# Key weights ahead of the last chunk, two gates per decay, and transposes that fill gaps, in a fused adaLN, RG-LRU and sparse attention block

## The chip, the cores and the metric

The kernel runs as one program on the 8 cores of one Trainium2 chip. Each core owns 64 of the 512 tokens and repeats the work on all tokens that its own need. The time is device microseconds of the slowest core; a span is what a core takes from its first to its last instruction. TensorE is called PE, VectorE DVE, ScalarE ACT, GpSimd POOL and SyncE SP.

## The reference

One layer, batch 1, 512 tokens, width 1024, all in float32:

```python
mod = silu(c) @ w_ada + b_ada                       # shift, scale, gate
h = rms_norm(x, norm_g) * (1 + scale) + shift
x_lru, z_lru, q, k_cmp, v_cmp, k_slc, v_slc, k_win, v_win, gate_logits, z_nsa = split(h @ w_in)
xc = causal_depthwise_conv(x_lru, conv_w, conv_b)   # 4 taps
r, i = sigmoid(xc @ w_rg_a + b_a), sigmoid(xc @ w_rg_x + b_x)    # 8 blocks of 64
a = exp(-8 * r * softplus(-lam)); u = sqrt(1 - a * a) * (i * xc)
h_lru = scan(a * h + u)
y_lru = rms_norm(h_lru, g_out_lru) * silu(z_lru)
# keys and queries rms-normalised; compressed keys through a gelu MLP; compressed,
# selected and window branches with ALiBi, mixed by sigmoid(gate_logits)
y_nsa = rms_norm(o_nsa, g_out_nsa) * silu(z_nsa)
out = x + gate * (concat(y_lru, y_nsa) @ w_out)
```

With 512 tokens the selected branch sees all 8 blocks and the window all tokens, so both are causal attention with keys of their own.

## The kernel before

Each engine has its own program, written out by hand in order (`sync_program`, `pool_program`, `act_program`, `dve_program`, `pe_program`); they meet through semaphores. All large transfers stand in one queue, SP's, and land in the order in which SP issues them.

**Head.** x comes in four tiles of 128 tokens. ACT squares them, DVE forms reciprocals, tiles 0 and 1 are scaled by DVE (L648), tiles 2 and 3 by ACT in halves of 512 columns (`x_scale`, L357). PE transposes 128x128 blocks of x (`turn_x`, L961); chunks 0 to 3 of x in front of the first layer, chunks 4 to 7 in between (`turn_late`).

**First layer.** The input width is cut into KC = 8 chunks of 128. For chunk k the two parts of w_ada (`ada`, 2 x 512 KB, four slots) are reduced against silu(c) by DVE (`modulate`, L656), which gives shift and scale of that chunk as columns. ACT forms h in two copies (`h_parts`: h_hi at L384, h_f at L387), DVE the rest h_lo (`h_low`, L678). The weights w_a[k] (384 KB, x_lru and the compressed branch's columns, six blocks of 128) are split in a_hi (ACT's `a_high`, L374; in chunks 0 and 7 DVE's, L704) and a_lo (DVE, L673). PE then does 18 products of 128x128 by 128x512 per chunk (L981): a_hi h_hi, a_lo h_hi, a_hi h_lo.

**Keys and values.** w_kv comes in two parts of 1 MB (`kv_raw`), split by ACT (`kv_half`, L407) and DVE (`kv_low_part`, L728). For each of four token tiles, `kv_high` does 16 products (L1027, L1028; h_lo and h_hi with kv_hi, over eight chunks) and `kv_low` 8 (L1035). Tiles 0 and 1 use PSUM banks 6 and 7, which the transposes of x used before, and tiles 2 and 3 banks 0 and 1, which hold x_lru before.

**Gates and decay.** ACT copies x_lru out of PSUM (`lru_out`, `newest_tap`), DVE does the three other taps (`conv`, L744). `gates_of(ct)` (L1049, four channel tiles) multiplies with the block diagonal weights into banks 2 and 3; it waits until ACT has read the gates of the tile before (`rg_tanh`). ACT's `rg_act(ct)` is three tanh (L442, L445), its `decay(ct)` exp, tanh and square (L450 to L453). `tile_out(t)` is ACT's square and copy of one token tile of keys and values (L435, L436). Then come q (`q_project`, L1058), z, the first layer of the compression (`hidden`, L1082), the transposes of the normalised keys (L1108; DVE's kn at L824), scores, and the end, in which DVE and ACT set the pace.

The order of PE around the change is, before: chunk 0 ... chunk 7, key tiles 0 and 1 in full, gates 0, kv_high(2), gates 1, kv_low(2), part of kv_high(3), gates 2, the rest of it, gates 3, kv_low(3). SP issues ada and w_a of all eight chunks, then kv_raw, q_w and the rest; two waits ahead of kv_raw are for the squares of x, whose space it takes, and for the first matmul.

## Time and profile before

| | us |
|---|---|
| median of 3 runs | 133.06 (132.63 to 134.07) |
| the profiled execution | 133.43 |
| its span, slowest core (core 1) | 131.6 |
| spans of the other cores | 129.4 to 130.5 |
| PE busy on core 1 | 116.7 (89%) |
| DVE busy | 109.0 (83%) |
| ACT busy | 89.2 (68%) |
| transfers | 36.06 MB, 274 GB/s in the mean |

The profile page is of one execution on its slowest core; the trace holds all eight. Matmuls are pipelined: the length of one in the trace is longer than its distance to the next, so the distance is what they cost. The granted clock of TensorE is printed as 0.994 to 1.000 for all cores.

### The profile page before, as it was taken

How to read it: one execution, taken by the hardware profiler on the slowest of the kernel's cores; microseconds unless marked ns; L12 is line 12 of the kernel's file. 1: busy time of each engine (PE TensorE's matmuls, PEld its weight loads, DVE VectorE, ACT ScalarE, POOL GpSimd, SP SyncE). 2: the span in 40 equal slices, each digit the busy share in tenths (PEclk: the TensorE clock that was granted, in tenths of full speed). 3: DMA queues.
4: the chain of work that ended last, by engine and by line, in shares of the span. 5: the costliest groups of instructions: out<-in, count | busy, mean ns of one | idle time of the engine just before them, and what ended most of it. 6: DMA issues, size and time to landing. Idle time of an engine off the chain costs nothing.

```text
span 131.6 us, 2043 instructions; the slowest of 8 cores (129.4 to 131.6 us)
## 1 busy us (share of the span) xinstructions
PE 116.7 (89%) x698; PEld 80.7 (61%) x698; DVE 109.0 (83%) x261; ACT 89.2 (68%) x170; POOL 15.8 (12%) x27
## 2 busy tenths in 40 slices
PE   2800959999999999999999999999999999999980
PEld 1200647788888888888857655666665676662650
DVE  4858689998899895629997998628998999998891
ACT  4089695575357529199347959999673699998600
POOL 6500000000000003930000000000890000000000
PEclk9999999999999999999999999999999999999999
DMA  1999999999999999999999998107999999997002
GB/s 31 200 259 320 359 325 350 354 335 313 344 331 326 341 329 321 322 298 353 349 341 339 329 329 296 45 0 249 284 244 309 344 361 326 271 329 316 7 0 80
DMA packets 7707, 36.06 MB, mean 274 GB/s; under 512 B 1041, under 2 KB 1425, under 8 KB 5394
## 3 DMA queue, kind: packets, MB, share of 16 engines
q1 hardware_dynamic: 7538, 35.81, 84.3%
q10 hardware_dynamic: 160, 0.13, 0.3%
q8 instruction: 5, 0.08, 0.2%
q14 instruction: 4, 0.03, 0.1%
HBM read 35.68 MB, written 0.26 MB: 273 GB/s over the span
## 4 chain that ended last, share of the span: by engine, by line
PE 68%; DVE 13%; DMA 8%; ACT 4%; SPq 2%; issue 2%; DVEq 0%
PE ps L981 27%; DMA ada_w<-ada 8%; PE ps L1027 6%; PE ps L1035 6%; PE ps L1028 6%; PE ps L1069 5%; PE ps L1082 5%; PE ps L1049 3%; PE ps L1058 3%; PE ps L1127 2%; DVE gate_r L778 2%; SPq L233 2%; DVE sc_sb L845 1%; PE ps L961 1%; DVE sc_sb L853 1%
## 5 line engine op out<-in xcount | busy, mean ns | idle before, releaser
L981 PE MATMUL ps<-h_hl,a_hi 128*128 128x512 f32 x96 | 25.5, 412 | 0.8 <-ACT h_hl L384 0.8
L981 PEld LDWEIGHTS ps<-h_hl,a_hi 128*128 128x128 f32 x96 | 19.2, 201 | 5.4 <-ACT h_hl L384 1.2
L656 DVE CUSTOM_DVE_ANT_0 ada_w<-ada_w,c_b,cols_sb 128x1024 f32<-128x1024 f32 x16 | 20.5, 1279 | 1.1 <-DMA ada_w<-ada 1.1
L981 PE MATMUL ps<-h_hl,a_lo 128*128 128x512 f32 x48 | 14.3, 428 | 0.0
L961 PE MATMUL ps<-ident,xt 128*128 128x128 f32 x32 | 6.6, 351 | 8.0 <-DVE xt L648 7.0
L1027 PE MATMUL ps<-kv_hi,h_hl 128*128 128x512 f32 x32 | 12.7, 397 | 0.0
L1028 PE MATMUL ps<-kv_hi,h_hl 128*128 128x512 f32 x32 | 12.5, 390 | 0.0
L374 ACT ACTIVATE a_hi<-a_raw 128x768 fp32r<-128x768 f32 x6 | 5.1, 846 | 9.7 <-PE ps L981 8.6
L961 PEld LDWEIGHTS ps<-ident,xt 128*128 128x128 f32 x32 | 4.9, 178 | 11.0 <-issue 8.6
L981 PEld LDWEIGHTS ps<-h_hl,a_lo 128*128 128x128 f32 x48 | 9.6, 206 | 2.0
L673 DVE TENSOR_TENSOR a_lo<-a_raw,a_hi 128x768 fp32r<-128x768 f32 x8 | 7.7, 959 | 1.7 <-ACT a_hi L374 1.6
L325 POOL TENSOR_SCALAR bias<-bias 64x512 f32<-64x512 f32 x2 | 3.0, 1488 | 45.9 <-DVE h_hl L678 45.8
L744 DVE SCALAR_TENSOR_TENSOR lru_h<-lru_x,cols_sb,lru_h 128x512 f32<-128x512 f32 x12 | 8.1, 744 | 0.0
L1035 PE MATMUL ps<-kv_lo,h_hl 128*128 128x512 f32 x32 | 8.0, 397 | 0.0
L1027 PEld LDWEIGHTS ps<-kv_hi,h_hl 128*128 128x128 f32 x32 | 6.0, 188 | 2.8 <-issue 1.6
L492 ACT ACTIVATE sc_sb<-sc_sb,negmax 128x512 f32<-128x512 f32 x8 | 5.7, 718 | 2.8 <-DVE negmax L845 2.8
L1035 PEld LDWEIGHTS ps<-kv_lo,h_hl 128*128 128x128 f32 x32 | 5.8, 188 | 2.8 <-issue 1.6
L1183 PE MATMUL ps<-out_w,y 128*64 128x256 f32 (+1 forms) x48 | 7.4, 453 | 0.0
L778 DVE CUSTOM_DVE_ANT_0 gate_r<-gate_r,c_b 128x1024 f32<-128x1024 f32 x6 | 7.3, 1220 | 0.0
L1082 PE MATMUL ps<-w,cmp_x 128*62 128x256 f32 x64 | 7.3, 381 | 0.0
L728 DVE TENSOR_TENSOR kv_lo<-kv_raw,kv_hi 128x2048 fp32r<-128x2048 f32 x2 | 4.6, 2292 | 3.2 <-ACT kv_hi L407 3.2
L384 ACT ACTIVATE h_hl<-ps,mod,s 128x512 fp32r<-128x512 f32 x6 | 4.6, 771 | 3.2 <-DVE mod L656 3.1
(219 smaller groups left out, 244.6 us busy)
## 6 DMA issues: line engine op xcount, KB each, us to landing
ada_w<-ada SPq DMA_DIRECT2D x16, 512.0 KB, 14.3
w<-w SPq DMA_DIRECT2D x2, 2048.0 KB, 30.1
out_w<-w_o SPq DMA_DIRECT2D x4, 1024.0 KB, 21.6
a_raw<-w_a SPq DMA_DIRECT2D x8, 384.0 KB, 15.0
gate_r<-gate_rows SPq DMA_DIRECT2D x3, 1024.0 KB, 17.2
q_w<-w_q SPq DMA_DIRECT2D x2, 1072.0 KB, 24.7
xt<-x_rows SPq DMA_DIRECT2D x4, 512.0 KB, 7.4
kv_raw<-w_kv SPq DMA_DIRECT2D x2, 1024.0 KB, 18.8
```

Source lines behind the costliest of these rows:

```text
L656: v.tensor_tensor_reduce(out=r[:, part], in0=r[:, part], in1=c_b[:], scale=0.5, scalar=b_col[:, part, k:k + 1], op0=ALU.mult, op1=ALU.add, ...
L673: v.tensor_tensor(a_lo[k % A_HL][:], a_raw[k % A_RAW][:], a_hi[k % A_HL][:].bitcast(F32), ALU.subtract).then_inc(a_lo_ready, 1)
L744: v.scalar_tensor_tensor(out=lru_h[:, ct, :], in0=lru_x[:, ct, i:i + S], scalar=cols_a[:, ct, R_CW + i:R_CW + i + 1], in1=lru_h[:, ct, :], ...
L778: v.tensor_tensor_reduce(out=gate_r[n][:, j], in0=gate_r[n][:, j], in1=c_b[:], scale=0.5, scalar=0.0, op0=ALU.mult, op1=ALU.add, accum_out ...
L961: return flip(bank(B_T[k if k < 4 else k % 2])[:, t * P:(t + 1) * P], xt[:, t, k * P:(k + 1) * P], ident[:])
L981: return mm(dst, w[k % A_HL][:, m * P:(m + 1) * P], h[:, k, :], start=start, stop=stop)
L1027: mm(dst, h_lo[:, k, tok], kv_hi[k // 4][:, k % 4, :], start=(k == 0), stop=False)
L1028: mm(dst, h_hi[:, k, tok], kv_hi[k // 4][:, k % 4, :], start=False, stop=False)
L1035: last = mm(dst, h_hi[:, k, tok], kv_lo[k // 4][:, k % 4, :], start=False, stop=(k == KC - 1))
L1069: last = mm(ps[e * HD:e * HD + HD, B_Z, 0:256], h_own[:, k, :], (zn_w, zl_w)[n][k // 4][:, k % 4, e * 256:(e + 1) * 256], start=(k == 0), ...
L1082: last = mm(ps[w * HD:w * HD + 2 * NCMP, B_HID, 0:HID], cmp_x[w][:, var, j8, KV * var:KV * (var + NCMP)], w1[w][:, j, :], start=(j == 0), ...
L1183: last = mm(ps[e * OWN:(e + 1) * OWN, dst, 0:count], y[:, c0 + ct, :], out_w[(c0 + ct) // 2][:, (c0 + ct) % 2, e * 512 + first:e * 512 + f ...
```

## The change

SP issues kv_raw ahead of the last chunk's ada and w_a. PE does seven of eight chunks of kv_high for key tiles 0 and 1 ahead of the first layer's chunk 7, for which ACT first copies x's last transposed chunk out of bank 7 into SBUF (x_t7), splits both parts of kv ahead of `h_parts(7)`, and DVE does kv_low_part(0) ahead of modulate(7). kv_high(2) goes ahead of gates 0, so that fewer products stand between the sets of gates. ACT does rg_act(0) and rg_act(1) ahead of decay(0), and rg_act(2) ahead of tile_out(2). The second half of its square roots goes behind the copy of q. ACT scales the second halves of x's tiles 2 and 3 after h_parts(0). PE gets 25 more transposes of the identity, into bank 0 before that is used: 12 ahead of x's transposes and 5, 2 and 6 behind those of tiles 1, 2 and 3.

```diff
--- before.py
+++ after.py
@@ -117,7 +117,7 @@
     q_sqs, qn = sb("q_sqs", [P, 256], r_a + 22528), sb("qn", [P, 256], r_a + 23552)
 
     sq_out = [sb(f"sq_out{t}", [P, D], r_kv + 4096 * t) for t in range(T)]
-    x_t = sb("x_t", [P, 2, S], r_kv + 20480)
+    x_t, x_t7 = sb("x_t", [P, 2, S], r_kv + 20480), sb("x_t7", [P, S], r_lru + 8256)
     kv_raw = [sb(f"kv_raw{n}", [P, 4, 512], r_kv + 8192 * n) for n in range(2)]
     kv_lo = [sb(f"kv_lo{n}", [P, 4, 512], r_kv + 8192 * n, F32R) for n in range(2)]
     kv_hi = [sb(f"kv_hi{n}", [P, 4, 512], r_kv + 16384 + 8192 * n, F32R) for n in range(2)]
@@ -233,6 +233,11 @@
             sp.dma_start(xt[:, t, :], x_rows[t]).then_inc(x_in[t], 16)
         for k in range(KC):
 
+            if k == KC - 1:
+                sp.wait_ge(x_ss, T)
+                sp.wait_ge(c_mm, 1)
+                for n in range(2):
+                    sp.dma_start(kv_raw[n][:].rearrange("p k n -> p (k n)"), w_kv[n]).then_inc(kv_in[n], 16)
             if k >= ADA_SLOTS:
                 sp.wait_ge(mod_step, 2 * (k - ADA_SLOTS + 1))
             for part in (1, 0):
@@ -241,10 +246,6 @@
                 sp.wait_ge(a_lo_ready, k - A_RAW + 1)
             sp.dma_start(a_raw[k % A_RAW][:], w_a[k]).then_inc(a_in[k % A_RAW], 16)
 
-        sp.wait_ge(x_ss, T)
-        sp.wait_ge(c_mm, 1)
-        for n in range(2):
-            sp.dma_start(kv_raw[n][:].rearrange("p k n -> p (k n)"), w_kv[n]).then_inc(kv_in[n], 16)
         for n in range(2):
             sp.dma_start(q_w[n][:].rearrange("p k e n -> p (k e n)"), w_q[n]).then_inc(q_in[n], 16)
         sp.dma_start(bd[:].rearrange("p m c d -> p (m c d)"), bd_dram.rearrange("p m c d -> p (m c d)")).then_inc(bd_in, 16)
@@ -378,9 +379,9 @@
             act.wait_ge(turned, k + 1)
             act.wait_ge(s1_ready, k + 1)
             act.wait_ge(mod_step, 2 * k + 2)
-            if k in (2, 3):
-                act.wait_ge(x_t_ready, k - 1)
-            src = x_t[:, k - 2] if k in (2, 3) else bank(B_T[k % 2])
+            if k in (2, 3, KC - 1):
+                act.wait_ge(x_t_ready, min(k - 1, 3))
+            src = x_t[:, k - 2] if k in (2, 3) else x_t7[:] if k == KC - 1 else bank(B_T[k % 2])
             sc.activation(h_hi[:, k, :], src, ACT.Identity, bias=mod[:, k, 0:1], scale=s1[:, k:k + 1]).then_inc(h_hi_ready, 1)
             if k >= H_RING:
                 act.wait_ge(h_lo_ready, k - H_RING + 1)
@@ -392,14 +393,16 @@
             act.wait_ge(h_ready, k + 1)
             sc.activation(h_own[:, k, :], h_f[k % H_RING][:, S0:S], ACT.Copy).then_inc(own_ready, 1)
 
-        for half in range(2):
-            x_scale(2, half)
-            x_scale(3, half)
+        x_scale(2, 0)
+        x_scale(3, 0)
         h_parts(0)
-        for k in range(1, KC):
-            if k < KC - 1:
-                a_high(k)
+        x_scale(2, 1)
+        x_scale(3, 1)
+        for k in range(1, KC - 1):
+            a_high(k)
             h_parts(k)
+        act.wait_ge(turned, KC)
+        sc.activation(x_t7[:], bank(B_T[1]), ACT.Copy).then_inc(x_t_ready, 1)
 
         def kv_half(n):
             act.wait_ge(kv_in[n], 16)
@@ -416,9 +419,10 @@
                           bias=cols_a[:, ct, R_CB:R_CB + 1]).then_inc(cb_ready, 1)
 
         kv_half(0)
+        kv_half(1)
+        h_parts(KC - 1)
         lru_out(0)
         lru_out(1)
-        kv_half(1)
         newest_tap(0)
         newest_tap(1)
         lru_out(2)
@@ -456,10 +460,10 @@
         tile_out(1)
         act.wait_ge(lam_step, 16)
         rg_act(0)
+        rg_act(1)
         decay(0)
-        rg_act(1)
+        rg_act(2)
         tile_out(2)
-        rg_act(2)
         decay(1)
         rg_act(3)
         tile_out(3)
@@ -474,15 +478,18 @@
             sc.activation(z_raw[:, n, :], bank(B_Z)[:, 0:256], ACT.Copy).then_inc(z_out, 1)
 
         sc.activation(root[:, 5:6], eps[:], ACT.Sqrt)
-        for n in range(2):
+        def roots(n):
             act.wait_ge(one_less_a2, n + 1)
             sc.activation(lru_c[:, 2 * n:2 * n + 2], lru_c[:, 2 * n:2 * n + 2], ACT.Sqrt, scale=0.25).then_inc(sqrt_ready, 1)
+
+        roots(0)
         z_copy(0)
         for b in range(2):
             act.wait_ge(kt_mm, b + 1)
             sc.activation(k_st[:, b, 0, :], bank(B_KT[b]), ACT.Identity, scale=gk[:, b:b + 1]).then_inc(k_hi, 1)
         act.wait_ge(qt_mm, 1)
         sc.activation(q_st[:, 0], bank(B_QT)[:, 0:2 * P].rearrange("p (a n) -> p a n", a=2), ACT.Copy).then_inc(q_hi, 1)
+        roots(1)
 
         sc.activation(root[:, 6:7], eps[:], ACT.Exp)
 
@@ -672,6 +679,10 @@
                 dve.wait_ge(a_done, k - A_HL + 1)
             v.tensor_tensor(a_lo[k % A_HL][:], a_raw[k % A_RAW][:], a_hi[k % A_HL][:].bitcast(F32), ALU.subtract).then_inc(a_lo_ready, 1)
 
+        def kv_low_part(n):
+            dve.wait_ge(kv_hi_ready, 2 * n + 2)
+            v.tensor_tensor(kv_lo[n][:], kv_raw[n][:], kv_hi[n][:].bitcast(F32), ALU.subtract).then_inc(kv_lo_ready, 1)
+
         def h_low(k):
             dve.wait_ge(h_hi_ready, k + 1)
             dve.wait_ge(h_ready, k + 1)
@@ -708,9 +719,12 @@
             if k == KC - 1:
                 a_high(k)
             a_low(k)
-            if 1 <= k < KC - 1:
+            if 1 <= k < KC - 2:
                 modulate(k + 1, 1)
             h_low(k)
+            if k == KC - 2:
+                kv_low_part(0)
+                modulate(k + 1, 1)
             if k == 0:
                 modulate(1, 1)
             if k + 1 < KC:
@@ -722,10 +736,6 @@
                 link(v.scalar_tensor_tensor(out=c_silu[:], in0=c_t[:], scalar=1.0, in1=c_col, op0=ALU.add, op1=ALU.mult))
                 v.tensor_scalar(c_silu[:], c_silu[:], 0.5, None, ALU.mult).then_inc(c_ready, 1)
         link(v.memset(lru_x[:, :, 0:3], 0.0))
-
-        def kv_low_part(n):
-            dve.wait_ge(kv_hi_ready, 2 * n + 2)
-            v.tensor_tensor(kv_lo[n][:], kv_raw[n][:], kv_hi[n][:].bitcast(F32), ALU.subtract).then_inc(kv_lo_ready, 1)
 
         def clear_edges(ct0):
 
@@ -744,9 +754,8 @@
                     v.scalar_tensor_tensor(out=lru_h[:, ct, :], in0=lru_x[:, ct, i:i + S], scalar=cols_a[:, ct, R_CW + i:R_CW + i + 1],
                                            in1=lru_h[:, ct, :], op0=ALU.mult, op1=ALU.add).then_inc(conv_tap, 1)
 
-        kv_low_part(0)
+        kv_low_part(1)
         clear_edges(0)
-        kv_low_part(1)
         conv(0)
         clear_edges(2)
         conv(2)
@@ -970,12 +979,20 @@
 
         pe.wait_ge(ident_ready, 1)
         pe.wait_ge(cb_step, 2)
+
+        def keep_busy(count):
+
+            for n in range(count):
+                flip(bank(B_X[0])[:, 0:P], ident[:], ident[:])
+
+        keep_busy(12)
         for t in range(T):
             pe.wait_ge(x_ready, t + 1)
             for k in range(4):
                 last = turn_x(k, t)
                 if t == T - 1:
                     last.then_inc(turned, 1)
+            keep_busy((0, 5, 2, 6)[t])
         def product(k, m, w, h, start=False, stop=False):
             dst = bank(B_X[m] if m < CT else B_CMP[m - CT])
             return mm(dst, w[k % A_HL][:, m * P:(m + 1) * P], h[:, k, :], start=start, stop=stop)
@@ -995,7 +1012,7 @@
                 product(0, m, a_hi, h_hi, start=True)
                 product(0, m, a_lo, h_hi)
 
-        for k in range(KC):
+        def chunk(k):
 
             if k == 0:
                 first_chunk()
@@ -1019,6 +1036,9 @@
                     last.then_inc(xl_done, 1)
             last.then_inc(a_done, 1)
 
+        for k in range(KC - 1):
+            chunk(k)
+
         def kv_high(t, k0=0, k1=KC):
 
             dst, tok = bank(B_KV[t]), slice(t * P, (t + 1) * P)
@@ -1083,16 +1103,22 @@
                               start=(j == 0), stop=(j == 15))
             return last
 
+        pe.wait_ge(h_ready, KC - 1)
+        pe.wait_ge(x_t_ready, 3)
         kv_high(0, 0, 4)
         kv_high(1, 0, 4)
-        kv_high(0, 4, KC)
-        kv_high(1, 4, KC)
+        kv_high(0, 4, KC - 1)
+        kv_high(1, 4, KC - 1)
+        chunk(KC - 1)
+        kv_high(0, KC - 1, KC)
+        kv_high(1, KC - 1, KC)
         kv_low(0)
         kv_low(1)
+        pe.wait_ge(cb_ready, 1)
+        kv_high(2)
         gates_of(0)
-        kv_high(2)
+        kv_low(2)
         gates_of(1)
-        kv_low(2)
         kv_high(3, 0, 3)
         gates_of(2)
         kv_high(3, 3, KC)
```

## Rows read from the trace of the kernel before

**Rows 1.** Spans of cores 1 and 3, with the mean granted clock
```profile
core 1: 131.6 us, clock 0.998
...
core 3: 130.2 us, clock 0.999
```

**Rows 2.** Stretches, PE, core 1: start:end, length, busy (matmuls), granted clock, DMA share, GB/s
```profile
19.00:25.80 6.80, 6.77 (x17) 1.00 0.99 344
25.80:84.00 58.20, 58.20 (x277) 1.00 0.97 322
```

**Rows 3.** Chain of waits, core 1: start, us, what
```profile
19.03 8.62 PE ps L981 x24
...
45.86 10.93 PE ps L981 x48
...
67.67 1.02 PE ps L1049 x8
...
73.57 2.04 PE ps L1035 x8
...
76.99 1.02 PE ps L1049 x8
...
80.52 1.02 PE ps L1049 x8
...
83.57 3.76 PE ps L1058 x32
...
94.25 1.02 PE ps L1108 x8
```

**Rows 4.** Timeline of PE, core 4: start, us, what [idle before it]
```profile
13.32 1.94 PE L961 MATMUL ps<-ident,xt 128*128 128x128 f32 x8 [7.15 <-DVE xt L648]
15.52 1.74 PE L961 MATMUL ps<-ident,xt 128*128 128x128 f32 x8 [0.27 <-ACT xt L357]
18.21 1.20 PE L981 MATMUL ps<-h_hl,a_hi 128*128 128x512 f32 x4 [0.95 <-ACT h_hl L384]
...
23.28 0.96 PE L981 MATMUL ps<-h_hl,a_hi 128*128 128x512 f32 x3 [0.69 <-ACT h_hl L384]
```

**Rows 5.** Chain of waits, core 3, stretch 26 to 46 us
```profile
11.74 20.11 DMA a_raw<-w_a
...
33.48 5.92 PE ps L981 x24
```

**Rows 6.** Timeline of PE, the first key product of core 1, then of core 3
```profile
56.63 0.39 PE L1027 MATMUL ps<-kv_hi,h_hl 128*128 128x512 f32 x1
...
55.16 0.39 PE L1027 MATMUL ps<-kv_hi,h_hl 128*128 128x512 f32 x1
```

**Rows 7.** Timeline of DVE, core 1
```profile
9.19 1.29 DVE L685 SCALAR_TENSOR_TENSOR c_b<-c_b,ps 128x512 f32<-128x512 f32 x2 [1.18 <-ACT c_b L361]
...
92.49 1.41 DVE L824 TENSOR_TENSOR kn<-ps,rs_qk 128x256 f32<-128x256 f32 x4
```

**Rows 8.** Timeline of ACT, core 1
```profile
68.80 0.69 ACT L442 ACTIVATE lru_c<-ps,hb 128x512 f32<-128x512 f32 x1 [0.44 <-issue]
69.52 1.39 ACT L445 ACTIVATE lru_d<-ps,hb 64x512 f32<-64x512 f32 x2
71.67 0.82 ACT L450 ACTIVATE lru_d<-lru_c,n4sp 128x512 f32<-128x512 f32 x1 [0.76 <-DVE lru_h L772]
...
73.77 0.67 ACT L442 ACTIVATE lru_c<-ps,hb 128x512 f32<-128x512 f32 x1
...
84.41 0.38 ACT L435 ACTIVATE k_sq<-ps 128x256 f32<-128x256 f32 x1
...
85.10 0.81 ACT L450 ACTIVATE lru_d<-lru_c,n4sp 128x512 f32<-128x512 f32 x1
...
87.39 0.39 ACT L468 ACTIVATE q_sqs<-ps 128x256 f32<-128x256 f32 x1
```

**Rows 9.** Line L247, kv_raw, core 1, issued at 33.3 and 34.0: time to landing
```profile
DMA to landing us min/median/max: 17.6/18.8/20.0
```

## Prediction

> **What bounds the kernel now.** I read the spans of the cores first, because the time is that of the slowest: core 1 takes 131.6 us and core 3 130.2 us, and the profile says little of either until one asks what differs [rows 1]. Next come the stretches of TensorE (PE) on core 1: from 25.8 to 84 us it is busy for all 58.20 of 58.20 us, and before that, from 19.0 to 25.8, it is busy too but finishes only 17 matmuls [rows 2]. The chain of waits says the same in other words: 24 products of the first layer take 8.62 us at 19.03, while 48 of them take 10.93 us at 45.86 [rows 3]. The fast spacing is 10.93/48 = 0.228 us. With x slow ones at 512 columns / 1.2 GHz = 0.427 us, 0.427x + 0.228(24 - x) = 8.62 gives x = 16, so core 1 runs at the lower level of 1.2 GHz until about 19.03 + 16 x 0.427 = 25.9. The printed granted clock stays 1.00 there, so the spacing is what is to be read. The loss is 16 x 0.20 = 3.2 us.
>
> Core 4 is the counter-example: its first four products take 1.20 us at 18.21, already at 2.4 GHz, and all that its PE had done in the 7 us before were 16 transposes of x from 13.32 on, the second eight already quicker (1.74 against 1.94 us) [rows 4]. It gained little: chunk 1 began only at 23.28, after a wait for h_hi. On core 3, also quick from the first product, the chain leads through w_a[3], which landed at 11.74 + 20.11 = 31.85; its product started at 33.48, 1.6 us later, after a_high and h_hi on ScalarE (ACT) [rows 5]. So a warm PE catches up with the stream of weights, whose share stays 0.97 to 0.99 [rows 2].
>
> The last part is rigid. The first key product starts at 56.63 on core 1 and 55.16 on core 3 [rows 6]; the end is 75.0 us later on both (131.6 - 56.6, 130.2 - 55.2) [rows 1, 6]. What happens to that start, plus any new hole in PE's queue behind it, is what happens to the time.
>
> **The fillers.** c_b is complete at 9.19 + 1.29 = 10.48 [rows 7]. A slow transpose costs (1.94 - 0.38)/7 = 0.22 us (0.38, the length of a lone one, is my estimate from core 4's eight) [rows 4]. Twelve take 2.6 us and end at 13.1, just before the first transposes of core 4 at 13.32: free. The 5, 2 and 6 later ones stand in gaps: the first product waits for h_hi, not for PE. With a quick clock the last six take 0.7 us and are covered; with a slow one 1.3 us, of which about 0.75 would stick out. With PE at work from 10.5 on, earlier by 2.7 us than where core 4 needed to start, I expect 2.4 GHz on every core by the first product. On core 1 chunk 1 then begins where its h_hi lets it, near core 4's 23.3 plus a tenth, instead of 19.03 + 16 x 0.427 + 2 x 0.228 = 26.3: a gain of 2.9 us. On core 3 it is nothing, since chunk 3 waits for the same landing.
>
> A rule of the Trainium skill speaks against this part: its page "TensorE: Matmul & The Clock Gate", section "Part 4: PE-mode transpose", says that transposes don't bring the full clock, as they don't count as PE work in the same way. By it the fillers would give nothing; by core 4's row they do what is needed. The row decides, and the rule stays a rival below.
>
> **x's second halves late.** Two ACT scalings (2 x 0.63 us by my estimate) leave the way of h_hi(0), which then waits for DVE's second modulation. It comes about 0.5 us earlier, which chunk 1's own h_hi swallows on the cores bound by data. I take 0 to 0.3 on the slowest. The late halves run before w_a[1] is there; if they did not, a_high(1) would slip by up to 1.3.
>
> **Keys' weights ahead of chunk 7.** The bytes of the stream don't change; 2.1 MB pass ada[7] and w_a[7]. On SP the queue they pass holds only waits long met (x_ss, c_mm); w1[1] is issued later (it waits for mod 7), but q_w, bd, w2, w_z, the gate rows and w1[0] are all issued ahead of it and keep the stream full, so that costs nothing. On core 1, kv landed at 33.3 + 17.6 = 50.8 and 34.0 + 20.0 = 54.0 [rows 9]; the second of these is now the landing of w_a[7]. Then come two casts, h_hi(7) and a_low: ready near 55.1. PE arrives with 28 key products behind chunk 6 at 49.6 + 28 x 0.227 = 56.0. Cover 0.9 us; if it is gone PE waits by as much as is missing. Of the added waits, PE's for h(6) and x_t7 (kv_high(0) and all of PE stand behind it) is met while chunk 6 runs: the copy, under 1 us, follows h_parts(6) on ACT at once. DVE's kv_low_part(0) now stands ahead of modulate(7), and waits for the casts of kv[0], which landed 2 us and more before ada[7] will; it is covered by that landing. As PE had no hole from 25.8 to 84 [rows 2], moving 28 products earlier can gain nothing by itself.
>
> **The gates.** This is what I think costs. Before, 16, 14 and 10 key products stood between the four sets of gates. Now it is 8, 6 and 10, since kv_high(2) goes ahead of gates(0). From the start of one set to when ACT is done with it: release at 68.80 after a start at 67.67, 1.13 us [rows 3, 8], and rg_act, 69.52 + 1.39 - 68.80 = 2.11 us [rows 8]; with 0.04 to release PE, 3.28. PE's work in that time:
> gates(0), 1.02, and kv_low(2), 2.04 [rows 3]: 3.06, so PE waits 0.2.
> gates(1), 1.02, and six products, 1.38 (75.61 to 76.99) plus 0.2 for the first after gates [rows 3]: 2.6, so it waits 0.7.
> gates(2), 1.02, and ten products, 2.51 (78.01 to 80.52) [rows 3]: 3.53. ACT, with two gates ahead of a decay, must do decay(0), 73.77 - 71.67 = 2.10, and rg_act(2), 2.11 [rows 8]: 4.25, so it waits 0.7.
> Sum 1.6 us. Without the new order of ACT, decay(0) would stand ahead of rg_act(1) and gates(2) would wait 2 us more, so that edit is needed but doesn't pay all. Behind gates(3) ACT has a token tile (85.10 - 84.41 = 0.69), decay, rg_act, token tile and decay: 7.7 us; PE has gates, kv_low(3) and q (1.02 + 2.04 + 3.76) [rows 3]: 6.9. The square of q comes 0.8 late, where before it was in time (87.39 against 87.33) [rows 3, 8]. The normalised keys ended at 92.49 + 1.41 = 93.90 and PE wanted them at 94.25 [rows 3, 7]: a slack of 0.35. Another 0.3 of waiting. roots(1) behind q's copy delays GpSimd's last two products, wanted some 2 us later: 0.
> In all 1.9 us. Bounds: 0, if the waits are swallowed behind; 2.6, if each release costs 0.2 more.
>
> **The sum.** Core 1: 131.6 - 2.9 + 1.9 = 130.6. Core 3: 130.2 - 0.1 + 1.9 = 132.0, now the slowest. What was lost to luck with the clock on one core is handed back as a wait on all. The profiled execution took 133.43 for a span of 131.6, 1.8 more; 132.0 + 1.8 = 133.8, 0.5% above the median of the runs, 133.06.
>
> **Rivals.**
> (A) The forecast, 133.8; its own range 133.0 to 134.5, from the bounds of the gates. Chance 0.52.
> (B) One of the two costs is absent. If the holes at the gates are swallowed: core 3's 130.2 + 1.8 = 132.0. If the stream doesn't bind: with a start like core 1's, 131.6 - 2.9 - 0.3 + 1.9 + 1.8 = 132.1. For the first speaks that ACT idles in places; against it, PE's fixed 75.0. Chance 0.20.
> (C) Both are absent: 131.6 - 3.2 + 1.8 = 130.2, up to 130.5. Chance 0.08.
> (D) Slower: transposes don't raise the clock. Then core 1 keeps its slow products, its head start is minus 0.75, and the gates cost 1.9: 131.6 + 0.7 + 1.9 + 1.8 = 136.0. It decides as soon as one core still has products 0.43 apart behind 21 us. Cores 4 and 3 speak against it. Chance 0.07. The page of the Trainium skill named above would have it so.
> (E) Slower: w_a[7] or ada[7] comes more than 0.9 us after its place in the stream, and PE stands at chunk 7 on the slowest core; each us late is a us. With 1 us: 134.8. The landings of neighbouring cores differ by up to a us. Chance 0.13.
>
> Within 1% of 133.06 is 131.7 to 134.4 (about what a measurement of this kernel can tell from no change). Faster: C, and 0.07 of B and A's lower edge: 0.15. Slower: D, most of E (0.10) and A's upper edge (0.06): 0.23. Same: 0.62. The range of 8 in 10 leaves out C and D and little else: 131.8 to 135.2.
>
> **What would show it.** In the new profile: products 0.23 apart from the first one on all cores (fillers right; else D). Chunk 1 near 23.4 on core 1. The key products of tile 0 starting at 49.5 to 51 on every core and no wait ahead of chunk 7 (else E). PE waits ahead of gates(1), (2), (3) of 0.2, 0.7 and 0.7 us, released by ACT's tanh; if these are missing, B. Spans closer together, with the slowest no longer the one with the late clock. I'd be wrong most likely in how the landings of early chunks move once all eight cores run early, which no row shows.

## The result and the profile after

| | before | after |
|---|---|---|
| median | 133.31 (132.63 to 134.76, 6 runs) | 149.45 (148.86 to 149.74, 6 runs) |
| ratio to before | 1 | 1.1237, 95% interval 1.1192 to 1.1282 |
| span of the slowest core, profiled execution | 131.6 | 147.1 (core 5) |
| PE busy on that core | 116.7 | 133.8 |
| DVE, ACT busy on that core | 109.0, 89.2 | 108.9, 90.2 |
| mean transfer rate | 274 GB/s | 245 GB/s |

(The ratios here and below compare runs in the same state: of the kernel before those without such a fallen clock as is described next, of any other kernel those of its fastest group.)

Predicted were 133.8 us; measured were 149.45, 15.6 us or 11.7% more, and 14 us above the upper end of the range. The change is slower by 12%. The spans tell at once that this isn't one long chain of work become longer. The view of the cores, kernel after (it answers to [rows 1]):

```profile
core 0: 146.4 us, clock 0.839
core 1: 146.7 us, clock 0.840
core 2: 131.3 us, clock 1.000
core 3: 131.5 us, clock 1.000
core 4: 146.4 us, clock 0.841
core 5: 147.1 us, clock 0.840
core 6: 146.6 us, clock 0.841
core 7: 146.1 us, clock 0.838
```

Same program, same work: six cores take 146 to 147 us at a mean granted clock of 0.84, and cores 2 and 3 take 131.3 and 131.5 at 1.00. They go by pairs, (0,1), (2,3), (4,5), (6,7). The page of core 5, busy shares and granted clock in 40 slices of 3.7 us:

```profile
PE 133.8 (91%) x723; PEld 92.4 (63%) x723; DVE 108.9 (74%) x261; ACT 90.2 (61%) x171; POOL 15.8 (11%) x27
...
PEclk9999998888888888888888888888888888888887
```

PE has 17 us more to do and DVE nothing, though PE got only 25 instructions more. The clock line drops once, at the seventh slice, and never comes back. Closer, stretches of PE on core 0 (start:end, length, busy with matmuls, granted clock, share of DMA, GB/s):

```profile
22.00:22.50 0.50, 0.50 (x3) 0.91 1.08 371
22.50:23.00 0.50, 0.00 (x1) 0.81 1.04 371
30.00:60.00 30.00, 30.00 (x122) 0.81 1.00 325
100.00:130.00 30.00, 30.00 (x232) 0.81 0.90 282
```

And the same on core 2:

```profile
30.00:60.00 30.00, 30.00 (x137) 1.00 1.00 328
100.00:130.00 30.00, 27.28 (x244) 1.00 0.65 204
```

Just after 22 us the granted clock of core 0 falls to 0.81, a level of its own between the two that the prediction worked with: 0.81 of 2.4 GHz is 1.95 GHz. The 0.91 is the mean of the stretch in which it falls. From there on to the end it stays. Products are 0.262 us apart on core 0 from then on, where they are 0.227 apart on core 2. In the stretch from 30 to 60 core 0 does 122 matmuls where core 2 does 137; at the end core 0 is 146.4 - 131.3 = 15.1 us behind. Those 15 us are nearly the whole miss.

What the two cores had done before that. PE's timeline, kernel after, core 0, which fell:

```profile
9.85 2.79 PE L986 MATMUL ps<-ident 128*128 128x128 f32 x12 [3.61 <-DVE c_b L696]
12.43 1.91 PE L970 MATMUL ps<-ident,xt 128*128 128x128 f32 x8
...
18.07 1.21 PE L998 MATMUL ps<-h_hl,a_hi 128*128 128x512 f32 x4 [0.69 <-ACT h_hl L385]
...
23.03 1.86 PE L998 MATMUL ps<-h_hl,a_hi 128*128 128x512 f32 x6 [0.53 <-ACT h_hl L385]
```

The same view of core 2:

```profile
12.26 1.55 PE L970 MATMUL ps<-ident,xt 128*128 128x128 f32 x8
...
17.61 1.21 PE L998 MATMUL ps<-h_hl,a_hi 128*128 128x512 f32 x4 [0.47 <-ACT h_hl L385]
```

On both the first four products take 1.21 us, so both are at 2.4 GHz from the first product (core 4 of before had 1.20, [rows 4], core 1 of before began at 1.2 GHz, [rows 3]). The fillers do what they were put there for, on all eight cores. On core 0 the clock is lost 4 us later, before the wait at 23.03; core 2, with the same work behind it, keeps it.

**The part of the profile that the prediction was about.** Core 3 is at 1.00 and can be held against it. PE's timeline, kernel after, core 3, rows with a wait between 60 and 100 us:

```profile
72.32 1.09 PE L1069 MATMUL ps<-lru_h,bd 64*64 64x512 f32 x8 [0.23 <-ACT lru_d L449]
75.64 1.09 PE L1069 MATMUL ps<-lru_h,bd 64*64 64x512 f32 x8 [0.64 <-ACT lru_d L449]
79.84 1.09 PE L1069 MATMUL ps<-lru_h,bd 64*64 64x512 f32 x8 [0.63 <-ACT lru_d L449]
94.04 1.09 PE L1134 MATMUL ps<-ident,kn 128*128 128x128 f32 x8 [0.40 <-DVE kn L833]
```

Foretold were 0.2, 0.7 and 0.7 us ahead of gates 1, 2 and 3, and 0.3 ahead of the keys' transposes: 1.9 in all, and the rows add up to 1.9. (On the six fallen cores, where PE is slower, one wait of 0.43 us is left of the three at the gates.) Chunk 7 of the first layer comes without a wait on all eight cores, on core 2 at 56.20, so rival E is out; and the foretold span of such a core, 132.0 for the slowest, stands beside spans of 130.4 to 132.5 in all cores at 1.00 of the six runs.

### The profile page after: what moved, and what is told of

The parts are those of the page before. It is cut to its first block, busy times and chain, and to the rows that moved or that the text cites. A ratio compares the mean times of both kernels' runs of the same rounds, so it can differ in the third digit from the quotient of the medians.

```text
span 147.1 us, 2097 instructions; the slowest of 8 cores (131.3 to 147.1 us)
## 1 busy us (share of the span) xinstructions
PE 133.8 (91%) x723; PEld 92.4 (63%) x723; DVE 108.9 (74%) x261; ACT 90.2 (61%) x171; POOL 15.8 (11%) x27
## 4 chain that ended last, share of the span: by engine, by line
PE 77%; DMA 10%; ACT 4%; SPq 4%; issue 1%; DVE 1%; ACTq 0%
PE ps L998 23%; DMA a_raw<-w_a 10%; PE ps L1055 6%; PE ps L1089 6%; PE ps L1102 6%; PE ps L1209 6%; PE ps L1048 4%; PE ps L1047 4%; PE ps L1165 3%; PE ps L1078 3%; PE ps L1173 3%; PE ps L1153 3%; PE ps L1069 3%; SPq L244 2%; ACT lru_d L449 2%; PE ps L970 1%
## 5 line engine op out<-in xcount | busy, mean ns | idle before, releaser
L998 PE MATMUL ps<-h_hl,a_hi 128*128 128x512 f32 x96 | 27.3, 431 | 1.8 <-ACT h_hl L385 1.8
L998 PEld LDWEIGHTS ps<-h_hl,a_hi 128*128 128x128 f32 x96 | 20.4, 214 | 6.5 <-ACT h_hl L385 2.5
L1047 PE MATMUL ps<-kv_hi,h_hl 128*128 128x512 f32 x32 | 14.1, 440 | 0.0
L1048 PE MATMUL ps<-kv_hi,h_hl 128*128 128x512 f32 x32 | 13.9, 433 | 0.0
L326 POOL TENSOR_SCALAR bias<-bias 64x512 f32<-64x512 f32 x2 | 5.0, 2506 | 52.7 <-DVE h_hl L689 52.6
L986 PE MATMUL ps<-ident 128*128 128x128 f32 x25 | 4.7, 345 | 4.8 <-DVE c_b L696 4.8
L1047 PEld LDWEIGHTS ps<-kv_hi,h_hl 128*128 128x128 f32 x32 | 7.0, 218 | 3.3 <-issue 2.0
L1209 PE MATMUL ps<-out_w,y 128*64 128x256 f32 (+1 forms) x48 | 8.9, 526 | 0.0
L1102 PE MATMUL ps<-w,cmp_x 128*62 128x256 f32 x64 | 8.8, 438 | 0.0
L854 DVE CUSTOM_DVE_ANT_0 sc_sb<-ps,bias 128x512 f32<-128x512 f32 x8 | 5.2, 686 | 3.7 <-PE ps L1153 3.7
L986 PEld LDWEIGHTS ps<-ident 128*128 128x128 f32 x25 | 3.9, 181 | 6.4 <-issue 6.4
L1048 PEld LDWEIGHTS ps<-kv_hi,h_hl 128*128 128x128 f32 x32 | 7.0, 219 | 1.3
```

The source lines that it names most:

```text
L986: flip(bank(B_X[0])[:, 0:P], ident[:], ident[:])
L998: return mm(dst, w[k % A_HL][:, m * P:(m + 1) * P], h[:, k, :], start=start, stop=stop)
L1047: mm(dst, h_lo[:, k, tok], kv_hi[k // 4][:, k % 4, :], start=(k == 0), stop=False)
L1048: mm(dst, h_hi[:, k, tok], kv_hi[k // 4][:, k % 4, :], start=False, stop=False)
L1102: last = mm(ps[w * HD:w * HD + 2 * NCMP, B_HID, 0:HID], cmp_x[w][:, var, j8, KV * var:KV * (var + NCMP)], w1[w][:, j, :], start=(j == 0), ...
L1209: last = mm(ps[e * OWN:(e + 1) * OWN, dst, 0:count], y[:, c0 + ct, :], out_w[(c0 + ct) // 2][:, (c0 + ct) % 2, e * 512 + first:e * 512 + f ...
```

## The experiments

Theory 1: the clock falls because the fillers let both cores of a pair begin their dense products at the full clock, together; the rest of the change has no part in it. Its rivals: the longer dense stretch (the moved key products, the halves), an idle gap behind chunk 0, or the fillers as activity, wherever they stand. "Pairs fallen" counts pairs of neighbouring cores that lost the full clock for 0.81, seen by a mean under 0.96 over the span, over all runs of a kernel, four to a run; the time is that of the slowest core, so one pair that fell at 22 us makes a run one of 148 us. The runs come from several chips, and the kernel after itself lost 20 of 24 pairs at one time and 9 of 24 at another, so that only a count near none against one of a quarter or more says anything.

**Which part makes the clock fall.** The kernel after without its fillers:

```diff
-        keep_busy(12)
...
-            keep_busy((0, 5, 2, 6)[t])
```

> The changed kernel without its 25 filler transposes; all reordering stays. Theory 1 (the fillers make the granted clock fall to 0.81 on most cores at about 22 us, since all cores then start the first layer's products at full clock within half a microsecond of each other): the clock stays at 1.00 as in the kernel before, and the time is that of before plus the waits at the gates, about 1.9 us: 134.5 to 135.5 us. Rival theory 2 (the reordering, with denser work on all engines, makes it fall): the clock falls on some pairs of cores all the same and the time is 148 to 150 us.

135.35 us, ratio 1.0114 (1.0043 to 1.0185), pairs fallen 1 of 16; the before beside it 133.51, 2 of 28. The 14 us go with the fillers; the one pair of this kernel that fell did so late, as below. The other way round, the kernel before with the fillers and nothing else:

> The kernel before with the 25 filler transposes alone. Theory 1: the granted clock falls to 0.81 at about 22 us on some pairs of cores, 147 to 150 us. Theory 2: the clock stays at 1.00 and the fillers pay: slowest core 130.2 us, time 131.5 to 132.5 us.

Median 148.59 (134.06 to 148.87), pairs fallen 7 of 24, in five runs of six. In the sixth, the one profiled, all eight stay at 1.00:

```profile
core 0: 129.9 us, clock 0.996
...
core 4: 132.3 us, clock 1.000
```

So the fillers are enough to make it fall, and they don't always. Nor do they pay where it doesn't: 134.06, one run, is no better than before. Core 4, chain of waits of this kernel:

```profile
19.17 17.86 DMA a_raw<-w_a
37.80 0.77 ACT h_hl L384
38.61 1.69 PE ps L989 x6
```

A transfer of the first layer's weights lands at 19.17 + 17.86 = 37.03 and PE waits for what is made of it, as on core 3 of before [rows 5]. A head start of PE ends there.

**Which fillers.** The kernel after with only the 12 ahead of x's transposes, then with only the 5, 2 and 6 behind them:

```diff
-            keep_busy((0, 5, 2, 6)[t])
```

> The changed kernel with only the twelve fillers ahead of x's transposes. If what counts is at which clock the products start (theory 1a), the clock falls in those runs and pairs where the first products are already 0.23 us apart on both cores, and I expect that in most: 147 to 150 us. If it is the amount of filler work or the closed gaps between the transposes (theory 1b), half the fillers should let most cores through: 132 to 136 us.

```diff
-        keep_busy(12)
```

> The changed kernel with only the 5, 2 and 6 fillers behind the transposes of tiles 1, 2 and 3. PE starts at 13 us as before. By theory 1a about half of the cores have the full clock at their first product (as cores 3 and 4 of the kernel before, without fillers), so the fall comes in part of the runs, on fewer pairs: 134 us in some, 149 us in others. By theory 1b it lies like the run with twelve, 132 to 136 us.

148.96 us (136.42 to 149.96), 6 of 24 pairs, in five runs of six, and 149.35 (149.24 to 150.29), 12 of 20 pairs. Either set is enough. For the thirteen, runs of 134 us had been expected in between; there was none, and in the profile all eight cores have the full clock at the first product and fall. The twelve have three kinds of pair in one profile:

```profile
core 0: 132.2 us, clock 0.983
core 1: 132.6 us, clock 0.999
core 2: 146.3 us, clock 0.840
core 3: 147.3 us, clock 0.839
core 4: 137.4 us, clock 0.924
core 5: 137.5 us, clock 0.938
```

Cores 2 and 3 had the full clock at their first product, within 0.4 us of each other on their own spans, and fell. Cores 0, 1, 6 and 7 had 9 to 11 products 0.43 us apart (as on core 1 of before) among their first ones; they didn't fall, and the means of 0.98 on three of them hold a stretch at 1.2 GHz at the start. Cores 4 and 5 also began at 1.2 GHz, with 13 and 8 such products. They kept the clock at 22 us too and lost it much later. Core 4, stretches:

```profile
20.00:22.00 2.00, 2.00 (x6) 0.50 1.01 355
60.00:100.00 40.00, 38.10 (x248) 1.00 0.83 269
102.00:130.00 28.00, 28.00 (x212) 0.81 0.69 220
```

So there is a second kind of fall, at 101 us here, worth some 5 us (137.4 against 132.3) in place of 15. Six more pairs in other runs have means between 0.87 and 0.96 and must have fallen late too (my estimate from mean and span: two at about 50 us, four at about 100): one without fillers, one with the fillers alone, one with two transposes behind each product, three with the halves early (the last two kernels come below). It comes without fillers as well (the run of 138.66 us), and nothing here was tried on its cause. What follows is about the fall at 22 us.

**Thin products at the start.** If dense products at the full clock are what it takes, then the same clock with something thinner between the products should keep it. The kernel after with two transposes of the identity behind each of chunk 0's 18 products:

```diff
+            if k == 0:
+                for n in range(2):
+                    filler = flip(bank(B_T[0])[:, 0:P], ident[:], ident[:])
...
             pe.wait_ge(h_hi_ready, 1)
+            pe.wait_ge(h_ready, 1)
```

> The changed kernel with two transposes of the identity behind each of chunk 0's 18 products, so that products make up about half of PE's time there; the clock is full from the first one. Theory 1 (the granted clock falls where both cores of a pair start the dense products at full clock out of lighter work): the step is halved, fewer pairs fall than the 20 of 24 of the changed kernel; unfallen cores end about 2 to 3 us later, 134 to 135 us spans. Rival (any early activity at full clock makes it fall, dense or not): 18 or more of 24 pairs fall again, 149 to 152 us.

At first that gave 146.98, ratio 1.0307 (1.0193 to 1.0421), and nothing on the question: at that time, on that chip, every kernel was at about 0.9, the before too, with 143.17 us (141.49 to 144.43, 25 runs). Here the kernel before with late halves alone, core 0:

```profile
24.00:26.00 2.00, 2.00 (x13) 1.00 1.03 353
30.00:60.00 30.00, 30.00 (x122) 0.81 0.99 327
...
80.00:90.00 10.00, 10.00 (x52) 0.90 0.31 107
...
100.00:130.00 30.00, 30.00 (x246) 0.94 0.84 261
```

The same level, 0.81, but on all cores, later, and given back in part from 85 us on (on cores 6 and 7 from 74), while PE is busy without a gap. Later the same chip had the before at 133.29 again, so this isn't the kernel's and not the chip's for good. Three more kernels ran beside it. The kernel before with the late halves alone (142.96, ratio 0.9959, 0.9899 to 1.002), the kernel after with the halves early (143.78, 1.0072, 1.0019 to 1.0125), and the one without fillers with the gates put back (143.28, 1.0038, 0.9976 to 1.0101):

> The kernel before with the late second halves of x alone (ACT scales them behind h_parts(0)). Theory: h_hi(0) comes about 0.5 us earlier on most cores, the clock stays full on nearly all pairs as no filler raises it, and the span of the slowest core shrinks by 0 to 0.5 us: 132.6 to 133.5 us. Rival: the shorter gap ahead of the first product raises the share of pairs that fall above that of the kernel before (2 of 28).

> The changed kernel with x's second halves scaled early again; fillers and reordering stay. With the fillers alone 7 of 24 pairs fell, with all three parts 20 of 24. If the late halves make the difference (the first product comes sooner behind the last filler), this one lies near the fillers alone, 6 to 9 of 24. If the reordering does, it stays near 20 of 24. The median is 148 to 149.5 us by either, since one fallen pair is enough for the time.

> The changed kernel without fillers, and with gates 0 back ahead of kv_high(2) and ACT's old order of gates and decays: what is left is the move of seven chunks of key products ahead of chunk 7 and the late halves. Theory of the gates: without fillers the time was 135.35 us, with waits of 1.4 us ahead of gates 1 to 3 and 0.4 ahead of the keys' transposes. With 16, 14 and 10 products between the gates again these waits go; but gates 0 then stands only 20 products behind chunk 7, and waits for DVE's taps, by 0.5 to 1 us. So 134.0 to 134.8 us. Rival (the move of the products itself costs): 135.3 us again.

Their one finding is that with a clock at 0.81 for everyone even the change with its fillers (halves early) is within 1.3% of before. What they were to show was tried again where before kept its clock.

First the kernel after itself, and with it the thinned one:

> The changed kernel once more, as the reference for the three kernels beside it, since chips differ: on one all kernels ran at a clock of 0.9, the kernel before too. On a chip where the kernel before keeps the full clock: 18 to 22 of 24 pairs of cores fall to 0.81 at about 22 us, 149.4 us. On a chip where before too falls: within 1.5% of before, since both then run at the lowered clock.

> The changed kernel with two transposes of the identity behind each of chunk 0's 18 products (half as dense), now beside the changed kernel on the same chip. Theory 1 (dense products of both cores of a pair at the full clock from the first one on make the clock fall): fewer than half as many pairs fall as for the changed kernel. Rival (any early activity at full clock): as many pairs fall.

The kernel after repeats its time, 148.99 (148.68 to 149.2), with at least one pair in each of six runs, but only 9 of 24 pairs fell where 18 to 22 were expected. The thinned one takes 137.88 (137.29 to 142.0, ratio 1.036, 1.0332 to 1.0388) with 1 pair of 20 fallen, that one late (its mean is 0.95): none at 22 us. Its PE, core 0, has the full clock from the first product on:

```profile
18.98 0.47 PE L998 MATMUL ps<-h_hl,a_hi 128*128 128x512 f32 x1 [0.91 <-ACT h_hl L385]
19.29 0.38 PE L1001 MATMUL ps<-ident 128*128 128x128 f32 x2
19.42 0.48 PE L998 MATMUL ps<-h_hl,a_hi 128*128 128x512 f32 x1
```

Products with two transposes each are 0.44 to 0.46 us apart, so the 18 take about 4 us more. That costs, and still the kernel is 11 us faster than the one that does less.

**The late halves and the gap.** On the same chip, the kernel after with x's second halves scaled early as before:

```diff
-        x_scale(2, 0)
-        x_scale(3, 0)
+        for half in range(2):
+            x_scale(2, half)
+            x_scale(3, half)
         h_parts(0)
-        x_scale(2, 1)
-        x_scale(3, 1)
```

> The changed kernel with x's second halves scaled early again, beside the changed kernel on the same chip. If the late halves raise the number of fallen pairs (fillers alone: 7 of 24, all parts: 20 of 24), this one has 6 to 10 of 24. If they don't, 18 to 22 of 24.

149.3 us, 10 of 16 pairs, 7 of them at 22 us, against 9 of 24 of the kernel after beside it: no sign that the late halves have a part in it. And with no idle gap ahead of or in chunk 0, where PE did transposes until the products were ready (12 fillers instead of 6 behind the last of x's, and 12 more behind the first 12 products of chunk 0):

> The changed kernel with 12 instead of 6 fillers ahead of the first product and 12 more inside chunk 0, so that PE has no idle gap from 16 to 25 us. If what counts is the step from idle to dense products (theory 1c), fewer pairs fall than for the changed kernel; if it is the dense work at full clock itself (theory 1), as many or more, 149 to 150 us.

149.48 us, 8 of 20 pairs. Stretches of core 0, which fell:

```profile
22.00:22.50 0.50, 0.50 (x8) 1.00 0.87 334
22.50:23.00 0.50, 0.50 (x4) 0.90 1.05 369
24.00:26.00 2.00, 2.00 (x10) 0.81 1.01 346
```

It falls while PE is busy without a gap, so an idle gap isn't its cause; and transposes that come only behind 12 dense products don't save it.

**What the thinned kernels had besides.** They also waited for h_f ahead of the first product. The control is the kernel after with that wait alone:

```diff
             pe.wait_ge(h_hi_ready, 1)
+            pe.wait_ge(h_ready, 1)
```

> The kernel after with only the wait for h_f ahead of the first product that the kernels with thinned products had too, and no transpose between the products. Theory 1 (dense products at the full clock from the first on make it fall): pairs fall as in the kernel after, 9 of 24 or more, 148 to 150 us. Rival W (the later first product, by some 0.6 us, is what kept the clock in the thinned kernels): at most 2 pairs fall and the time is 133.5 to 135 us.

149.34 (135.81 to 150.43), 7 of 20 pairs. One run of five kept all its pairs and took 135.81. So the later start isn't what kept the clock in the thinned kernel; the transposes between the products are what is left. (7 of 20 stands on another chip than the thinned kernel's 1 of 20; that one's own reference had 9 of 24.) How few do? The kernel before with the fillers and one transpose behind each of the first 8 products only:

```diff
+            if k == 0 and m < CT and h is h_hi:
+                for n in range(1):
+                    flip(bank(B_T[0])[:, 0:P], ident[:], ident[:])
...
+            pe.wait_ge(h_ready, 1)
```

> The kernel before with the 25 fillers and one 128-column transpose of the identity behind each of the first 8 products of chunk 0 only. Theory 1 (what makes the clock fall is that both cores of a pair begin at the full clock with products without anything thin between them): with 8 products thinned the clock stays on most pairs (under 3 of 20 fallen), and since the spans of unfallen cores with fillers are 129 to 132.5 us, the time is 132 to 133 us, the same as before within 1%. If thinning has to go on beyond these 8, pairs fall as with the fillers alone (7 of 24 or more), and the median is 148 us or above.

133.87 (132.61 to 134.83), ratio 1.0033 (1.0003 to 1.0063), 0 pairs of 48. PE, core 2:

```profile
19.06 0.47 PE L989 MATMUL ps<-h_hl,a_hi 128*128 128x512 f32 x1 [1.30 <-ACT h_hl L384]
19.37 0.27 PE L992 MATMUL ps<-ident 128*128 128x128 f32 x1
...
22.82 2.89 PE L989 MATMUL ps<-h_hl,a_hi 128*128 128x512 f32 x12
```

Eight transposes, about 0.12 us each (products 0.35 apart in place of 0.23), are the difference between the fillers' 148.6 and this 133.9 us, with the wait for h_f, which did not keep the clock in the kernel after. The two ran on different chips, and no kernel with fillers and dense products ran on this one while it kept its clock, so that control is missing; on the three chips on which such kernels ran beside a quick kernel before, each of them lost a fifth of its pairs or more at 22 us. From 22 us on the products are as dense as ever, and the clock stays. So it isn't the dense stretch, it is how it begins. The bet on a time of 132 to 133 fell: even with the clock kept the fillers are worth nothing, the 1 us of thinning counted in.

**The parts without fillers.** The kernel after without fillers, and the same with the gates put back in their old order (all of them, and ScalarE's old order with them), against each other with the clock at 1.00:

```diff
-        pe.wait_ge(cb_ready, 1)
-        kv_high(2)
         gates_of(0)
-        kv_low(2)
+        kv_high(2)
         gates_of(1)
+        kv_low(2)
```

> The kernel after without its 25 fillers, on a chip on which the clock is hoped to stay at 2.4 GHz. Theory G (the gates cost): the waits ahead of the gates (0.2 + 0.6 + 0.6 us) and 0.4 us ahead of the keys' transposes remain, so 134.5 to 135.2 us, 1.1 to 1.9 us over before, and spans some 1 to 2 us above those of the second kernel. Rival M (the move of the products costs, not the gates' order): the same time here, and the second kernel is as slow.

> As the first, with layer 0's gates of chunk 6 back in their old place on TensorE and ScalarE's order of gates and decays that of before. Theory G: within 0.5 us of before (132.8 to 133.6 us), 1.2 to 1.9 us below the first kernel. Rival M: within 0.4 us of the first kernel, 134.5 us or more.

134.98 us (ratio 1.0124, 1.0092 to 1.0157) and 134.81 (1.0109, 1.007 to 1.0149), with 0 and 1 of 24 pairs fallen. My theory of the gates missed here: putting them back gives nothing back. The second kernel's waits, PE, core 5, rows with a wait from 60 us on:

```profile
67.06 1.09 PE L1067 MATMUL ps<-lru_h,bd 64*64 64x512 f32 x8 [0.46 <-DVE lru_h L754]
...
77.51 1.09 PE L1067 MATMUL ps<-lru_h,bd 64*64 64x512 f32 x8 [1.07 <-ACT lru_d L449]
```

With the last chunk behind 28 key products, x_lru is complete 6.4 us (28 x 0.227) closer to the gates; the convolution isn't done when gates 0 come (0.46), and ACT, behind by that much, is late for gates 2 (1.07). It adds up to 1.5 us in place of 1.9. So the gates' part had to be seen alone, in the kernel before (with it ScalarE's new order of gates, decays and token tiles):

```diff
+        pe.wait_ge(cb_ready, 1)
+        kv_high(2)
         gates_of(0)
-        kv_high(2)
-        gates_of(1)
         kv_low(2)
+        gates_of(1)
```

> The kernel before with only the gates' part of the change: the third key tile's first products ahead of gates 0, ScalarE's new order of gates and decays. Theory G (this order costs what the prediction said, wherever it stands): waits ahead of gates 1, 2 and 3 of 0.2, 0.6 and 0.6 us and 0.4 us ahead of the keys' transposes, 134.6 to 135.2 us. Theory M, after the run with the gates put back but the last chunk late, which cost as much (134.81): the cost is that of the late last chunk, whichever order the gates have (there gates 0 waited 0.5 us for the convolution and later gates 1.1 us for the tanh); then the gates' part alone, with gates that are ready early, costs under 0.5 us, 132.8 to 133.8 us.

135.58 us, ratio 1.0159 (1.0119 to 1.0199), 0.4 above what was expected, but with the waits expected. Its core 0:

```profile
73.11 1.09 PE L1049 MATMUL ps<-lru_h,bd 64*64 64x512 f32 x8 [0.23 <-ACT lru_d L445]
76.43 1.09 PE L1049 MATMUL ps<-lru_h,bd 64*64 64x512 f32 x8 [0.64 <-ACT lru_d L445]
80.63 1.09 PE L1049 MATMUL ps<-lru_h,bd 64*64 64x512 f32 x8 [0.63 <-ACT lru_d L445]
94.83 1.09 PE L1109 MATMUL ps<-ident,kn 128*128 128x128 f32 x8 [0.39 <-DVE kn L824]
```

The same four waits as in the kernel after, and the whole of the cost. So the new order costs 1.9 us of waits wherever it stands, and adding the late last chunk to it costs nothing more that could be seen (ratio 1.0124 against 1.0159). The late chunk costs 1.5 with the old order. Each of the two by itself costs about what both cost together, so neither makes up for the other.

**The late halves alone**, in the kernel before (ACT scales them late; no transfer is moved):

> The kernel before with only the second halves of x's early chunks transferred late. Theory: the first halves of the early chunks come 0.3 us sooner at most, and the cores that wait for data at the start are the slowest ones: 0 to 0.5 us below before (132.6 to 133.1 us). Rival: the second halves of chunk 1 are then late themselves, and the time is that of before or up to 0.5 us over it.

132.95 us, ratio 0.9995 (0.9962 to 1.0027), 1 of 48 pairs fallen: nothing. In all five kernels without fillers together 3 of 136 pairs fell, as rarely as in the kernel before (5 of 192). No version of these beats the kernel before.

## Why the prediction was wrong, step by step

**The step that failed** is in the part on the fillers: "I expect 2.4 GHz on every core by the first product", put down as a gain of 2.9 us on core 1 and nothing elsewhere. The expectation itself came true on all eight cores. What failed is that the step stopped there: it asked only whether the clock rises, and took for granted that what is granted afterwards stays, as it does in the trace of before [rows 1, 2]. The runs showed a fall to 0.81, 4 us after the first full-speed product and to the end, 15 us for the core that has it, on at least one pair in each of twelve runs. It was no rival either; the only one on the clock (D, transposes don't raise it) had it stay low. The trace of before couldn't show it, if it takes both cores of a pair: cores 3 and 4, quick from the first product there, each had a neighbour in the pair that began with products at 1.2 GHz (9 and 8 of them).

The Trainium skill, page "TensorE: Matmul & The Clock Gate", section "Part 1: The HAM clock gate", tells in a caveat of a peak-current limiter that takes a die to 13/16 of the clock once a third core of it runs dense matmuls, and holds it while the load lasts. The level (0.81) agrees with the traces here, and in the kernel after it stays to the end; in the time at which every kernel was slowed it was given back while PE was busy. That it takes the die, and takes it for dense work of three cores alone, the traces don't bear out: cores 2 and 3 stay at 1.00 beside 0 and 1 at 0.84, and the kernel before, dense on core 1 for 58 us [rows 2] and the same program on the seven others, keeps 1.00 in nearly all runs. By that rule before and after would be slowed alike and the fillers would change nothing; it was worth a rival, with the question what in this kernel decides on it.

**The other steps.** The prediction named the landings of the early chunks as the place where it would most likely be wrong; it was the clock.
- Fillers raise the clock: right, and rival D is out. The rule of the Trainium skill that the prediction weighed (page "TensorE: Matmul & The Clock Gate", section "Part 4: PE-mode transpose"), that transposes don't bring the full clock, isn't what the traces show: the first four products take 1.21 us on the core above where 12 fillers and 16 transposes of x, with 13 fillers among them, were all that PE had done from 9.85 us on.
- Fillers worth 2.9 us on core 1 and about nothing on cores bound by data: chunk 1 starts on core 1 at 23.39, near the 23.4 foretold and 2.7 us ahead of the 26.12 of before (the prediction reckoned 26.3), so the head start is there. It is then lost: with the fillers alone the key products of that core start at 55.57, 1.1 us ahead of before [rows 6], and those of the eight cores at 54.6 to 56.4, where in the kernel before they start at 54.3 to 56.6. The second half is what counts. With the clock kept, the ratio is 1.0033 with eight thinned products, and 134.06 us in the one such run without them.
- x's halves late, 0 to 0.3 us: 0.9995 alone; right.
- Key weights and seven chunks ahead, 0: right as put there, beside the new order of the gates. What it didn't say is that the step has a cost of its own, 1.5 us beside the old order, which the cost of the new order hides.
- Gates, 1.9 us from waits of 0.2, 0.7, 0.7 and 0.3: measured 0.23, 0.64, 0.63 and 0.40, and as a time 2.1 us alone and 1.7 with the rest but the fillers (0.0159 and 0.0124 of 133.3). The best-supported term of the sum; the waits weren't swallowed behind, which rules out C and the first half of B.
- The sum, 132.0 for the slowest core and 133.8 in all: cores at 1.00 have spans up to 132.9 in the runs of the kernel after, which with 1.8 outside them would be 134.7, inside the range. No run of it kept the clock on all cores; the nearest, with the wait for h_f as its only addition, took 135.81, just outside. The sum was a fair one for a clock that isn't there.

**What stays open.** Why a pair. In the profiles of all kernels with fillers and without thinned products (the time at which every kernel was slowed left out), 29 pairs had the full clock at both first products (0 to 2 products at 1.2 GHz). By the time of the first product on each core's own span, 15 of the 18 pairs whose cores were within 0.61 us of each other fell, and none of the 11 that were 0.72 us or more apart. That speaks for two cores that step up together. The bounds were drawn after the fact, though. The zero points of the two spans aren't known to be the same either: in all 15 pairs the falls of the two cores are 0.20 to 0.21 us apart on their own spans (of core 0 and 1 of the kernel after at about 22.26 and 22.06), so if one fall takes both at the same moment, the zero points are that far apart. Set right by it, the fallen pairs are up to 0.82 us apart, and no sharp bound is left. A kernel that holds one core of each pair back wasn't tried; so what is shown is that fillers bring the fall and thin first products avoid it, and that it takes both cores of a pair at the full clock is argued. Nor was it shown what the clock's control acts on, and why every kernel was at 0.9 at one time.

## What to carry to other kernels

A granted clock can fall as well as rise: before warming an engine up earlier, ask what all cores will then do at once, and look for a third level in the profile of every core, not of the slowest alone. A cold start on most cores may be what keeps the clock here; if one does start warm, let the first dense products be thin (here eight transposes, 1 us in all) and count fallen pairs over many runs, since one profile can come out clean. And of two reorderings that come together each has to be costed and run alone: here the gates' new order cost 1.9 us by itself, a number that could be read from the trace in advance, and hid the 1.5 us of the late chunk.

## What the runs showed of the hardware that I had not expected

- A granted clock of 0.81, reached within half a microsecond, by pairs of neighbouring cores, one pair or all four, and kept for 120 us. It makes products 0.262 us apart in place of 0.227.
- The same level can come late, at 101 us in the twelve fillers' profile, without fillers too, for some 5 us.
- What decides on the early fall lies in the first few microseconds: 1 us of thinner work at 19 to 22 us changes the remaining 110.
- It is a matter of chance per run: with the fillers alone 7 of 24 pairs, in the kernel after 20 of 24 in its first six runs and 9 of 24 in the next six, in the kernel before 5 of 192, counted without the time at which every kernel was slowed.
- At one time a chip had every kernel at 0.81, on core 0 of one of them from 27 us on and partly back from 85; later the same chip kept 1.00.
